# A place of its own for the last attention head's keys and queries, the last two heads' sample scores at the stage's end, and a third output group begun early

## What was changed

The keys of head 7 get a place in `h_lo`, which is free once the last projection is done, and so do its query rows, with semaphores of their own; SyncE issues these keys right after the second half of the out-projection's weights and before the first value pages, which were issued ahead of both. The scores of head 6 move from the middle of its softmax to the end of the stage, ahead of those of head 7; both stand before head 7's gate. The bank that took the sample projections also serves as the third output bank, and TensorE begins three groups of the output product in the last head instead of two.

```diff
-        pjs = m.ps("pj_s", [P, 512])
+        pjs = c.more_ps
+        k_last = m.twin("k_last", h_lo, [P, NPG, DEC, A_DIM], F32)
+        q_last = m.twin("q_last", h_lo, [P, DEC, A_DIM], F32, NPG * DEC * A_DIM * 4)
+        kl_in, ql_in = m.sem("kl_in"), m.sem("ql_in")
...
+            def load_pages_of(h, dst, landed):
+                for b in range(DEC):
+                    for g in range(NPG):
+                        sp.dma_start(dst[:, g, b, :],
+                                     io.cache_k[ds(page[NPG * b + g], 1), :, ds(h * A_DIM, A_DIM)].rearrange("a p n -> (a p) n")
+                                     ).then_inc(landed, 16)
+
             def load_keys(h):
                 sp.wait_ge(c.score_done, h + 1)
...
+                load_pages_of(h, c.k_head, c.kh_in)
...
-            def load_queries(h, j, turn):
+            def load_queries(h, j, turn, dst=c.q_head, landed=c.qh_in):
                 sp.wait_ge(smp_out[j], 64 * (turn + 1))
...
                     store_kv(h, 0)
                     load_keys(h)
                     load_queries(h, 0, A_HEADS // 2 - 1)
+                else:
+                    load_pages_of(h, k_last, kl_in)
                     for b in range(2):
                         load_pages(sp, c, io.cache_v, c.v_first[:, b], b, c.v_in[b])
-                else:
-                    load_keys(h)
                     for t in range(NT):
                         sp.dma_start(c.x_again[:, t, :], io.x_prompt[t * P:(t + 1) * P, :]).then_inc(c.x_in[t], 16)
                     store_kv(h, 1)
-                    load_queries(h, 1, A_HEADS // 2 - 1)
+                    load_queries(h, 1, A_HEADS // 2 - 1, q_last, ql_in)
...
                     if t == 0 and with_sum:
                         smp_sum(h + 2, j)
-                    if t == 0 and isinstance(h, int) and h == A_HEADS - 2:
-                        score_head(nc, dve, c, h, chain)
...
-            score_head(nc, dve, c, A_HEADS - 1, chain)
+            score_head(nc, dve, c, A_HEADS - 2, chain, c.k_head, c.q_head, c.kh_in, c.qh_in, A_HEADS - 1)
+            score_head(nc, dve, c, A_HEADS - 1, chain, k_last, q_last, kl_in, ql_in, 1)
             gate_o(A_HEADS - 1)
...
                 pe.wait_ge(o_gated, end)
-                for g in range(2):
+                for g in range(3):
                     for h in range(first, end):
-                        out_product(nc, c, c.out_ps[:, g, :], g, h, h == 0, False)
+                        out_product(nc, c, c.out_banks[g], g, h, h == 0, False)
...
                     pe.wait_ge(raw_ready, NT * A_HEADS)
+                    pe.wait_ge(smp_summed, A_HEADS)
                     out_partial(0, 4)
...
-            for g in range(2):
+            for g in range(3):
                 out_group(g, A_HEADS - 1)
             for j in range(4):
                 nc.tensor.matmul(o_ps[QUADS[j], :], zero[:], wo[:, 0, 0:512], start=True, stop=True)
-            out_group(2)
             pe.wait_ge(p_normed, 1)
...
+            c.more_ps = a.ps("more_ps", [P, 512])
+            c.out_banks = (c.out_ps[:, 0, :], c.out_ps[:, 1, :], c.more_ps[:])
```

More of the change, by code:

```diff
@@ L288, in store_kv @@
                 sp.dma_start(io.g_rows[:, cols], sg[0:DEC, j, NT, :]).then_inc(smp_out[j], 16)
+            def load_pages_of(h, dst, landed):
[4 more added lines that the diff above has]
+                                     ).then_inc(landed, 16)
             def load_keys(h):
                 sp.wait_ge(c.score_done, h + 1)
[L292 to L296, removed]
-            def load_queries(h, j, turn):
+                load_pages_of(h, c.k_head, c.kh_in)
+            def load_queries(h, j, turn, dst=c.q_head, landed=c.qh_in):
                 sp.wait_ge(smp_out[j], 64 * (turn + 1))
-                sp.dma_start(c.q_head[:], io.q_rows[:, ds(h * A_DIM, A_DIM)].partition_broadcast(P)).then_inc(c.qh_in, 16)
+                sp.dma_start(dst[:], io.q_rows[:, ds(h * A_DIM, A_DIM)].partition_broadcast(P)).then_inc(landed, 16)
             load_x(NT)
@@ L623, in head @@
                     if not (isinstance(h, int) and h == A_HEADS - 1):
-                        score_head(nc, dve, c, h - 1, chain)
+                        score_head(nc, dve, c, h - 1, chain, c.k_head, c.q_head, c.kh_in, c.qh_in, h)
                 for t in (0, 2):
@@ L772, in _, with score_head @@
             values(A_HEADS - 1, 1)
[L775 to L779, removed]
+def score_head(nc, dve, c, h, chain, keys, queries, keys_in, queries_in, loads):
+    dve.wait_ge(keys_in, 16 * NPG * DEC * loads)
+    dve.wait_ge(queries_in, 16 * loads)
+    chain(nc.vector.tensor_tensor(keys[:], keys[:], queries[:].unsqueeze(1).broadcast_to([P, NPG, DEC, A_DIM]),
                                   ALU.mult))
     for g in range(NPG):
-        last = nc.vector.tensor_reduce(c.score[:, g, :, ds(h, 1)], c.k_head[:, g], AX_X, ALU.add)
+        last = nc.vector.tensor_reduce(c.score[:, g, :, ds(h, 1)], keys[:, g], AX_X, ALU.add)
     last.then_inc(c.score_done, 1)
@@ L828, in build_sample_attention_and_out @@
                   (gain_in := m.sem("gain_in"), 16), (0, 1, 2, NT, NT - 1))
-        more_ps = m.ps("more_ps", [P, 512])
-        banks = (c.out_ps[:, 0, :], c.out_ps[:, 1, :], more_ps[:])
+        banks = c.out_banks
         sp_ps = m.ps("sp_ps", [P, 2, 512])
```

## What the kernel has to compute

```python
def attention_layer(x, q_pos0, k_past, v_past, norm_g, w_in, q_g, k_g, w_out):
    h = rmsnorm(x, norm_g)
    q, k, v, g = jnp.split(h @ w_in, 4, axis=-1)
    q = rope(rmsnorm(q, q_g), pos)          # per head
    k = rope(rmsnorm(k, k_g), pos)
    k_all = k if k_past is None else concatenate([k_past, k])
    v_all = v if v_past is None else concatenate([v_past, v])
    o = moba_attention(q, k_all, v_all, q_pos0)
    return x + (o * jax.nn.silu(g)) @ w_out, k, v
...
    yp = attention_layer(x_prompt, 0, None, None, ...)
    k_past, v_past = cache_k[j, page_table], cache_v[j, page_table]
    ys = attention_layer(x_sample, PAST_LEN, k_past, v_past, ...)
    # then y = mlstm_layer(...) of both
```

## Where the time went without the edit

| what | value |
|---|---|
| time, median of 3 | 1124.94 us |
| span of the profiled execution | 1125.1 us |
| TensorE busy in the span | 1026.8 us (91%) |
| VectorE busy | 621.1 us (55%) |
| TensorE busy from 260 to 289.3 us | 12.73 us of 29.30 |
| TensorE busy from 310 to 340 us | 28.10 us of 30.00 |
| gate of head 7 on VectorE (L616) | starts at 312.52 us |
| first transposes of the next stage (L986) | start at 314.32 us |

### Its profile

The page is one execution under the profiler, slowest core; times in us unless marked ns, Lnnn a source line. Parts: engine busy times, 40 slices in busy tenths (PEclk is TensorE's granted clock), DMA queues, the critical chain, the costliest instruction groups (busy, mean ns, idle before and its releaser), DMA issues. The chain is left out here.

```text
span 1125.1 us, 16223 instructions
## 1 busy us (share of the span) xinstructions
PE 1026.8 (91%) x5962; PEld 738.4 (66%) x5962; DVE 621.1 (55%) x1075; ACT 401.8 (36%) x705; POOL 298.3 (27%) x205
## 2 busy tenths in 40 slices
PE   6899999994899689998798799999999999997998
PEld 4677777773445388898586276856776486634776
DVE  6556777874732679996143653364435453446332
ACT  5334443431210323334435325442535334414210
POOL 2434544330100333331423214131423142110000
PEclk9999999998899889999799899999999999998999
DMA  9253454656682144444458774677558664944221
GB/s 254 75 149 76 134 144 131 139 150 171 185 273 87 46 78 150 153 157 167 143 162 272 278 245 160 226 271 269 183 174 297 215 196 146 331 150 151 75 75 76
DMA packets 167213, 191.68 MB, mean 170 GB/s; under 512 B 23430, under 2 KB 111350, under 8 KB 165574
## 3 DMA queue, kind: packets, MB, share of 16 engines
q1 hardware_dynamic: 154558, 159.15, 44.9%
q0 software_dynamic: 6000, 24.35, 7.3%
q10 hardware_dynamic: 6584, 7.23, 1.9%
HBM read 135.59 MB, written 55.22 MB: 170 GB/s over the span
## 5 line engine op out<-in xcount | busy, mean ns | idle before, releaser
L2006 DVE SCALAR_TENSOR_TENSOR state<-state,s_all,outer 128x1024 f32<-128x1024 f32 x64 | 81.3, 1299 | 94.5 <-ACT outer L1840 78.9
L2153 PE MATMUL col_ps<-h_hi,ring_hi 128*128 128x260 f32 x448 | 129.6, 289 | 0.0
L2153 PE MATMUL col_ps<-h_hi,ring_lo 128*128 128x260 f32 x448 | 127.1, 284 | 0.0
L2153 PE MATMUL col_ps<-low,ring_hi 128*128 128x260 f32 x448 | 127.0, 284 | 0.0
L680 PE MATMUL out_ps<-w_hi_a,h_hi_a 128*128 128x512 f32 x256 | 106.0, 414 | 3.8 <-POOL w_lo_a L486 3.8
L680 PE MATMUL out_ps<-w_lo_a,h_hi_a 128*128 128x512 f32 x256 | 100.9, 394 | 0.0
L680 PE MATMUL out_ps<-w_hi_a,h_lo 128*128 128x512 f32 x256 | 100.8, 394 | 0.0
L486 POOL TENSOR_TENSOR w_lo_a<-w_in,w_hi_a 128x1024 fp32r<-128x1024 f32 x28 | 77.3, 2782 | 74.7 <-PE pj_s L668 38.9
L1840 ACT ACTIVATE outer<-v_bcast,k_cols 128x512 f32<-128x512 f32 x128 | 81.8, 711 | 25.8 <-DVE state L2006 11.4
L2153 PEld LDWEIGHTS col_ps<-h_hi,ring_hi 128*128 128x128 f32 x448 | 85.3, 190 | 7.6 <-issue 7.5
L1459 PE MATMUL xm_ps<-h_hi_c,w_col_hi 128*128 128x260 f32 x304 | 88.4, 291 | 0.0
(11 more groups left out here) (337 smaller groups left out, 2065.4 us busy)
## 6 DMA issues: line engine op xcount, KB each, us to landing
state<-in_state_C SPq DMA_DIRECT2D x64, 512.0 KB, 6.1
out_C_sample<-state SPq DMA_DIRECT2D x64, 512.0 KB, 6.0
w_in<-in_a_w_in SPq DMA_DIRECT2D x64, 256.0 KB, 5.6
ring_raw<-in_m_w_in POOLq DMA_DIRECT2D x28, 512.0 KB, 7.4
shared<-in_m_w_in SPq DMA_DIRECT2D x20, 512.0 KB, 4.5
k_head<-in_cache_k SPq DMA_DIRECT2D x128, 64.0 KB, 1.9
v_bcast<-keep_v_rows SPq DMA_DIRECT2D x32, 256.0 KB, 7.8
v_pages<-in_cache_v SPq DMA_DIRECT2D x12, 512.0 KB, 6.2
```

The lines of the kernel that those rows point to most:

```text
L2006: nc.vector.scalar_tensor_tensor(out=state[:, i % 4], in0=state[:, i % 4], scalar=s_all[:, 0, h, b:b + 1], in1=outer[:, g], op0=ALU.mult, ...
L2153: last = nc.tensor.matmul(col_ps[:, u % 4, 0:HALF], a[n % RING][:, k, :], b[:, k, s * HALF:(s + 1) * HALF], start=(k == 0 and j == 0), sto ...
```

## Expected

The prediction took VectorE's wait for head 6's query rows, which idles TensorE, as the stall around the change. Gains of 5 + 6.2 = 11.2 us, nearly all kept, gave 1113.5 us, range 1106 to 1120.

## Timing with the edit

Run time stayed within half a per cent, down by 0.43%.

The changed kernel takes 1119.38 us (median of 10 runs) against 1125.09 us for the kernel before (10 runs beside them): ratio 0.9957, 95% interval 0.9941 to 0.9973, so it is faster by 4.8 us, between 3.0 and 6.6. The ratio and its interval are taken over all these runs; the two medians alone lie 5.7 us apart. The forecast was a gain of 11.4 us.

A forecast was written before the change was run, and what follows sets the result against it.

The forecast's parts named there:

- The stall: Head 6's scores on VectorE wait 13.02 us for query rows; moving them starts the last head some 14 us earlier.
- Not all of it at the stage's end: Last head's query rows, requested at 293 behind queued loads, land at 301 to 302; stage ends about 5 us earlier.
- The seven products: Next stage's third output group: seven of its eight products leave, saving 6.2 us where TensorE is busy 28.1 of 30.
- the case against my forecast: Rows land ten microseconds later, TensorE idles, next stage starts at lower clock: 1129 us; slower by over 0.3% given 0.07.
- Room for the products: In the last head, TensorE has room for the seven added products before the last query rows land.
- The sum: Whole kernel: 5 us from the stage's end plus 6.2 us from the products, 11.2 us, nearly all kept.

## Review

### Why the forecast was right in part

The main cause of the measured outcome: the change freed some 14 us of the last attention head, but the stage's end stayed where it was, because the last query rows still landed at 307.5 us (306.5 before). Their store stands in SyncE's program behind value pages and residual rows, 4 MB of loads. It stood there before the change too, but then these loads were out by 289.7 us, before the rows were computed (292.3 us). Now the rows are computed at 278.4 us, and their store still waits until the loads have gone out, at 287.9 us, and then behind them in the queue. With the stores and the query load put in front of these loads, and nothing else changed, the rows are asked for at 285.2 instead of 299.3 us, the next stage starts at 304.7 instead of 313.9 us, and the ratio to the kernel before goes from 0.9957 (0.9941 to 0.9973) to 0.9891 (0.9853 to 0.9929). What the changed kernel does gain, 4.8 us, is the third output group's work, done in the time that the removed stall left free: with that group put back into the next stage, the ratio is 1.0016 (0.9994 to 1.0039).

**The stall, right.** Forecast was that head 6's softmax would follow at about 265 us and that the last head would start some 14 us earlier. The softmax went on at 265.63, and TensorE's transposes of it began 13.9 us earlier.

**Not all of it at the stage's end, right; its size, wrong.** This is the step that failed. I added up 7.5 MB at 275 GB/s, 27 us, put the last request at 293 us, the landing at 301 to 302, and so the stage's end 5 us earlier. The request went out at 299.27, the rows were used at 307.52 after a wait of 7.84 us, and the next stage began 0.42 us earlier. The 8.3 us from request to use were about as forecast (8.4); the term that failed is the backlog ahead of the request: the stores were done 34.7 us after 264.6, not 27. The sum took one rate for all loads, and scaled it by the share of time that the DMA engines were busy. That share does not fix the rate: in the kernel before it was 1.01 from 268 to 272 us with 61 GB/s moved, and 1.02 from 276 to 280 us with 412. Two things were slower than the sum. From 268 to 272 us, while head 6's query rows came in, the engines of the changed kernel moved 58 GB/s, though 2 MB of weights had been issued behind them. And the sixteen key pages behind those weights took SyncE 15.18 us to issue, not 8.05 as before, so that the 4 MB went out only from 281.9 to 287.9 us and the stores after them. The two hang together: single pages took up to 3.1 us to issue before 274 us and 0.33 us each from 278 us on. How the 7.7 us divide between them was not measured. The Trainium skill, "DMA: Bandwidth & Descriptors", section "Queues, rings and completion order", says that each DMA engine takes the descriptors of a ring in order. The trace agrees: the small stores waited 5.6 us behind the loads, and 1.2 us when they stood ahead of them.

**The seven products, right in kind, short in size.** The forecast was 6.2 us from a next stage that TensorE bounds. The stretch from its first transposes to the fourth output group shrank from 10.93 to 6.35 us, that is 4.58. TensorE had idled 9.57 us by then and began at 0.50 of the clock (the 1.2 GHz level), with 3.28 us where 1.98 were needed before. With the stores and the query load in front of the 4 MB that idle time was 1.84 us, the clock 1.00, and the stretch 4.73 us: 6.20 less than before, as forecast. I had the lower clock only in the case against my forecast, not in the sum.

**Room for the products, right.** The forecast was that TensorE would have time for them before the last query rows land. It was through with the last head at 304.3 us, ahead of the rows at 307.5. That room was the condition of the whole gain: in the kernel before, without the stall removed, the third group begun early took the stage's end from 314.32 to 320.22 us and the time did not fall (ratio 1.0009, 0.9985 to 1.0034).

**The sum.** Measured in the timelines: 0.42 + 4.58 = 5.0 us in place of 5 + 6.2 = 11.2. The later stages only moved, as forecast: layer 1's products start 5.0 us earlier.

### What to carry to other kernels

Where a value goes out through memory and comes back, its store is on the critical path as much as its load: put both ahead of the loads that nobody waits for yet, in a queue that takes them in turn. A stall that is removed gives nothing until the next thing that sets the stage's end moves too, but it makes room for work that can be brought forward; the two have to be judged together. A backlog is added up with a rate for each kind of load, read from a stretch where that kind runs alone, and with the time that the issuing engine needs when the queue ahead of it is full.

### What the runs showed of the hardware beyond that

- A load of 0.5 MB that spreads eight rows over all partitions in pieces of 512 bytes is slow even with nothing beside it. In the changed kernel the last head's rows were asked for at 299.27 and used at 307.52 us, and the engines moved 0.53 MB from 298 to 312 us, all of it this load: some 64 GB/s, against 379 to 408 GB/s from 276 to 280 and from 288 to 296 us, while weights, value pages and residual rows came in. What is issued behind such a load is held up with it: with the stores and the query load put in front of the value pages, the rows were asked for at 285.20 and the pages issued from 286.58 us on, and up to 292 us the engines moved 58 and 61 GB/s, as the windows of that kernel show.

```profile
284.00:288.00 4.00, 3.29 (x19) 2.06 (x17) 0.79 (x4) 1.68 (x4) 0.00 (x0) 1.00 0.20 58
288.00:292.00 4.00, 3.45 (x8) 1.54 (x9) 3.48 (x13) 1.68 (x6) 0.00 (x0) 1.00 0.54 61
```

- Issuing is not free of what stands in the queue: the same sixteen page loads of 64 KB were issued in 8.05 us in the kernel before, 7.5 us after the 2 MB of weights, and in 15.18 and 15.30 us right behind the slow rows and these weights in the changed kernel and in the one with the stores in front.
- TensorE's clock can fall after little idle time, and the same idle time need not bring it down. In the kernel before with only the third output group begun early, the next stage began at 320.22 us after idle times of 0.68 and 1.84 us, and the clock stood at 0.50, the 1.2 GHz level, from 322 to 324 us. In the kernel before itself the idle times were 0.67 and 1.84 us, and it stayed at 1.00. With TensorE busy all the time it was at 0.84 from 324 to 326 us and at 1.00 from 326 to 328 us. The Trainium skill, "TensorE: Matmul & The Clock Gate", section "Part 1: The HAM clock gate", says that the throttled state is the default and that activity releases it; the rows here agree, with the clock back at 1.00 while TensorE works without a pause.
